# Moving the decay differences of a gated recurrence from VectorE to GpSimd

## What was changed

`rec_diff` goes from VectorE's program to GpSimd's, where all sixteen calls stand one after the other behind the fetches of the adaLN weights for layer 0. The two operations of a level are the same. The wait on the buffer is coarser: before, a level waited for the scale of the level two before it; after, both levels of a pair wait for both scales of the pair before. Two numbers of the adaLN schedule in the FFN of layer 0 move by one step: the sums begin at step 4 and not 3, and one reduction stands at step 25 and not 24.

```diff
             for n in range(2 * KC, ADA_FFN1):
                 ada_load(n)
+
+            def rec_diff(half, level):
+
+                E, G, Gk = rE[:, level % 2], rG[half], rGk[half]
+                pool.wait_ge(s["r_G"], half + 1)
+                if LEVELS * half + level > 2:
+                    pool.wait_ge(s["r_q"], LEVELS * half + (level - 1) // 2 * 2)
+                if level < LEVELS:
+                    h = gh(level)
+                    v = lambda y: y.rearrange("p (b two h) -> p b two h", two=2, h=h)
+                    mid = v(G)[:, :, 0, h - 1:h].to_broadcast([P, 1024 // (2 * h), h])
+                    pool.tensor_tensor(v(E)[:, :, 0, :], mid, v(Gk)[:, :, 0, :], ALU.subtract)
+                    i = pool.tensor_tensor(v(E)[:, :, 1, :], v(G)[:, :, 1, :], mid, ALU.subtract)
+                else:
+                    v = lambda y: y.rearrange("p (h t n) -> p h t n", t=2, n=P)
+                    end = v(G)[:, :, 0, P - 1:P].to_broadcast([P, 4, P])
+                    pool.tensor_tensor(v(E)[:, :, 0, :], end, v(Gk)[:, :, 0, :], ALU.subtract)
+                    i = pool.tensor_copy(v(E)[:, :, 1, :], v(G)[:, :, 1, :])
+                i.then_inc(s["r_D"], 1)
+
+            for half in range(2):
+                for level in range(1, LEVELS + 1):
+                    rec_diff(half, level)
...
-            def rec_diff(half, level):
-
-                E, G, Gk = rE[:, level % 2], rG[half], rGk[half]
-                dve.wait_ge(s["r_G"], half + 1)
-                if LEVELS * half + level > 2:
-                    dve.wait_ge(s["r_q"], LEVELS * half + level - 2)
...
                 for scale in scales:
                     rec_scale(*scale)
-                for half, o in products_at(step + 1):
-                    if o >= 2:
-                        rec_diff(half, o - 1)
                 if step == 14:
...
-    late = {3: [6], 12: [7], 17: [8], 18: [9], 24: [10]}
+    late = {3: [6], 12: [7], 17: [8], 18: [9], 25: [10]}
...
-    first, last, n0, n1 = (3, 28, ADA_FFN0, ADA_FFN1) if f == 0 else (3, 18, ADA_FFN1, 2 * ADA_BLOCKS * KC)
+    first, last, n0, n1 = (4, 28, ADA_FFN0, ADA_FFN1) if f == 0 else (3, 18, ADA_FFN1, 2 * ADA_BLOCKS * KC)
```

## What the kernel has to compute

```python
def hgrn2_mixer(h, w_in, w_out, gnorm_gain, lower_bound):
    proj = h @ w_in
    q, f, i, g = jnp.split(proj, [HGRN_FWD, 2 * HGRN_FWD, 2 * HGRN_FWD + D_MODEL], axis=-1)
    q = jax.nn.silu(q.astype(jnp.float32))
    fg = lb + (1.0 - lb) * jax.nn.sigmoid(f.astype(jnp.float32))
    logf = jnp.log(fg)
    kin = 1.0 - fg
    ...
        G = jnp.cumsum(gq, axis=2)
        diff = G[:, :, :, None, :] - G[:, :, None, :, :]
        decay = jnp.exp(jnp.where(tri, diff, -jnp.inf))
        A = jnp.einsum('bhtk,bhsk,bhtsk->bhts', qq, kq, decay)
        o = jnp.einsum('bhts,bhsv->bhtv', A, vq) + jnp.einsum('bhtk,bhkv->bhtv', qq * jnp.exp(G), state)
```

## The kernel as it stood

| | |
|---|---|
| time, median of 3 runs | 838.95 us (838.82 to 839.56) |
| profiled execution | 838.95 us, span 836.9 us |
| PE busy | 818.4 us (98%) |
| DVE (VectorE) busy | 604.7 us (72%) |
| ACT (ScalarE) busy | 436.9 us (52%) |
| POOL (GpSimd) busy | 64.6 us (8%) |
| mean granted TensorE clock | 0.999 |

### One profiled run, no edit

How to read it: one execution, slowest core, us unless ns; L and a number is a source line. 1 busy time by engine, 2 the same in 40 slices (tenths; PEclk the granted TensorE clock), 3 DMA queues, 4 the chain that set the end, 5 groups by cost and what they waited for, 6 DMA issues and landing times.

```text
span 836.9 us, 12202 instructions
## 1 busy us (share of the span) xinstructions
PE 818.4 (98%) x4864; PEld 670.3 (80%) x4864; DVE 604.7 (72%) x771; ACT 436.9 (52%) x565; POOL 64.6 (8%) x122
## 2 busy tenths in 40 slices
PE   7899999999999999999999999999999999999998
PEld 3678889888888887887788888878778888887886
DVE  1787797798788786777676876899979666545544
ACT  5366454455455565433344375897686544334421
POOL 3010111111111000021111000000010000000000
PEclk9999999999999999999999999999999999999999
DMA  9998878888877545898888845443445477766521
GB/s 318 368 355 267 294 238 256 266 261 255 269 250 254 188 151 184 280 316 290 293 271 284 292 168 196 152 148 108 153 153 188 164 231 226 248 200 187 167 99 51
DMA packets 122140, 189.06 MB, mean 226 GB/s; under 512 B 5715, under 2 KB 91080, under 8 KB 122084
## 3 DMA queue, kind: packets, MB, share of 16 engines
q1 hardware_dynamic: 109828, 146.10, 53.6%
q0 software_dynamic: 12256, 42.18, 14.7%
HBM read 187.18 MB, written 1.09 MB: 225 GB/s over the span
## 4 chain that ended last, share of the span: by engine, by line
PE 78%; DVE 10%; ACT 4%; issue 4%; DMA 3%; SPq 1%; DVEq 0%; ACTq 0%
PE bank L497 67%; DMA arena<-in_ada_w_dram 2%; DVE wlo L1454 2%; PE bank L745 2%; PE bank L773 2%; PE bank L726 1%; PE bank L890 1%; PE bank L754 1%; PE bank L581 1%; DVE wlo L1462 1%; DVE arena L1885 1%; ACT whi L1027 1%; DVE arena L1599 1%; DVE acc L1475 1%; PE bank L534 1%
## 5 line engine op out<-in xcount | busy, mean ns | idle before, releaser
L1454 DVE TENSOR_TENSOR wlo<-raw,whi 128x2048 fp32r<-128x2048 f32 x119 | 271.7, 2287 | 38.1 <-ACT whi L1027 37.8
L1027 ACT ACTIVATE whi<-raw 128x2048 fp32r<-128x2048 f32 (+1 forms) x125 | 235.7, 1888 | 24.3 <-DMA raw<-in_attn_w_qkv_dram 15.0
L497 PE MATMUL bank<-whi,hT_hi 128*128 128x512 f32 (+1 forms) x728 | 195.2, 392 | 0.9 <-ACT hT_hi L1027 0.8
L497 PE MATMUL bank<-wlo,hT_hi 128*128 128x512 f32 (+1 forms) x752 | 193.4, 381 | 0.0
L497 PE MATMUL bank<-whi,hT_lo 128*128 128x512 f32 (+1 forms) x728 | 187.1, 381 | 0.0
L497 PEld LDWEIGHTS bank<-wlo,hT_hi 128*128 128x128 f32 x752 | 137.4, 188 | 27.8
L497 PEld LDWEIGHTS bank<-whi,hT_hi 128*128 128x128 f32 x728 | 129.3, 188 | 30.4 <-issue 7.7
L497 PEld LDWEIGHTS bank<-whi,hT_lo 128*128 128x128 f32 x728 | 132.7, 188 | 26.1
L1475 DVE SCALAR_TENSOR_TENSOR acc<-ada_w,cact,acc 128x1024 f32<-128x1024 f32 x80 | 102.3, 1279 | 8.9 <-DMA ada_w<-in_ada_w_dram 7.6
L1294 ACT ACTIVATE arena<-bank 128x256 f32<-128x256 f32 x44 | 14.5, 381 | 159.7 <-PE bank L497 159.7
L1812 DVE TENSOR_TENSOR arena<-bank,arena 128x256 f32<-128x256 f32 x44 | 16.6, 420 | 96.8 <-ACT arena L1294 96.8
(11 more groups left out here) (192 smaller groups left out, 750.6 us busy)
## 6 DMA issues: line engine op xcount, KB each, us to landing
raw<-in_ffn_w_dram SPq DMA_DIRECT2D x88, 512.0 KB, 4.9
ada_w<-in_ada_w_dram POOLq DMA_DIRECT2D x80, 512.0 KB, 4.9
raw<-in_attn_w_qkv_dram SPq DMA_DIRECT2D x60, 512.0 KB, 5.6
raw<-in_ffn_w_dram SPq DMA_DIRECT2D x22, 1024.0 KB, 5.0
raw<-in_hgrn_w_in_dram SPq DMA_DIRECT2D x16, 1024.0 KB, 5.4
arena<-in_ada_w_dram SPq DMA_DIRECT2D x16, 512.0 KB, 10.4
raw<-in_attn_w_qkv_dram SPq DMA_DIRECT2D x4, 1024.0 KB, 5.0
raw<-in_attn_w_out_dram SPq DMA_DIRECT2D x4, 1024.0 KB, 6.6
```

What stands on the lines that cost most here:

```text
L497: mm = nc.tensor.matmul(dst[t][c][:, 0:n], lhs[:, k0 + k, t * P:(t + 1) * P], w[:, k, c * 512:c * 512 + n], start=start and k == 0, stop=s ...
L1027: return nc.scalar.activation(dst, src, ACT.Copy)
L1454: nc.vector.tensor_tensor(wlo[:, m % RAW, :], raw[:, m % RAW, :], fp(hi_of(m)), ALU.subtract).then_inc(s["split"], 1)
```

## Timing with the edit

The kernel now needs 0.75% more time.

The changed kernel takes 845.89 us (844.59 to 846.48, 4 runs) against 839.25 us for the kernel before in the same measurement: a ratio of 1.0075, 95% interval 1.0056 to 1.0092, so 6.6 us slower.

The account below looks back on a forecast made before the run. TensorE was taken to bound the whole kernel. Getting back half of its 3.2 us idle time, some 1.5 us, with nothing counted for the adaLN sums, gave 837.5 us, range 835.6 to 843.

Parts of the forecast that it names:

- The shifted adaLN sums: FFN of layer 0: TensorE is always fed there, so moving the sums was counted as nothing.
- The price of a difference on GpSimd: Decay levels: 1.1 us for 512 columns, between a floor of 0.49 us and an estimated ceiling of 1.46 us.
- Half of TensorE's idle time back: Decay levels, recurrent layer: of TensorE's 3.2 us idle in 76 us, some 1.5 us would be saved.
- a chain of differences, exponential and scale on GpSimd's side: Between pairs of scaled queries: four differences 4.4 us, exponential 0.61, scale 0.69; about 6 us, against 7.5 us before.
- little more than now: Same stretch with VectorE's 2.29 us split fitted in: about 8.2 us, judged barely above the existing 7.5 us.
- The rival at 845 us: Decay levels: 1.46 us per difference, GpSimd and VectorE blocking each other, six level steps losing about 1 us each; chance 0.3.
- a chain of 9.4 us: Slower case with mutual blocking: 5.8 + 2.3 + 1.3 us for differences, split, and exponential with scale.

## Looking back

### Why the prediction was wrong

The main cause of the 6.6 us is not the move to GpSimd but one number in the adaLN schedule, which puts a reduction one step later. With that number changed and nothing else, the kernel took 842.79 us against 838.94 (ratio 1.0048). With one copy of 0.16 us moved in VectorE's order, and nothing else, the changed kernel went from 6.6 us over the kernel before (845.89 us) to 2.4 us over it (841.31 us). The differences on GpSimd with the old schedule took 841.76 us against 838.94 (ratio 1.0036). Alone, the two parts cost 3.9 and 2.8 us.

**The shifted adaLN sums, counted as nothing because TensorE is always fed in that layer.** This step failed, and it was the largest. That TensorE is always fed before the change says that every wait in that layer ends in time there; it does not say by how much. The late start of the sums was indeed worth nothing (839.13 us against 838.94). The later reduction was not a sum but a chain: TensorE reduces and, two steps later, turns (transposes) the result, VectorE copies it out of its bank, and TensorE needs that bank at step 28 of the FFN. One step later, the copy fell into a step in which VectorE first waits for the SiLU of that step's own product, and TensorE stood still for 2.85 us. With the copy ahead of that wait the stop was gone.

**The clock.** No term stood for it. In the profiled run of the changed kernel the matmuls behind the stop took 1.56 and 1.91 us for four instead of 1.07, and the granted clock was 0.72 over 6 us; later, 0.75 over 4 us and 0.91 over 8 us, an estimated 1.7 us lost each time. Of the 6.9 us by which its span is longer, 2.85 is the stop, 3.4 the two stretches of lower clock, and 0.6 the recurrent layer. Neither stretch can be laid to the stop for certain. In the run with the later reduction alone the same 2.85 us stop was followed by full-speed matmuls, and that run had its two stretches at 36 to 44 and 524 to 532 us. The later stretch also stood at 520 to 528 us (0.69 and 0.88) in a run with the differences on GpSimd and the old schedule, in which TensorE had no idle time from 440 to 480 us. What decides it is left open here. Such stretches of 1.7 us each are a likely reason why the runs with the later reduction alone spread from 841.34 to 846.26 us, but only one of those runs has a trace.

**The price of a difference on GpSimd, 1.1 us.** It was right where nothing stands against it: with fills in the place of the splits, 1.03 to 1.29 us, and 1.52 to 1.53 us for the first operation of the two lowest levels. With VectorE's split beside it the same instruction took 3.1 to 3.5 us, and with a fill in the place of the split 1.11 us. That two instructions of these kinds exclude each other is what the Trainium skill (SBUF — State Buffer, in "Who interferes with whom") states: the second input of a VectorE instruction comes through a read interface that GpSimd's reads share. By that rule a fill has no input and does not collide, and the trace agrees, with 1.11 us beside 3.35.

**Half of TensorE's idle time back, some 1.5 us.** This failed in its sign: the differences on GpSimd alone cost 2.8 us. The prediction compared a chain of differences, exponential and scale on GpSimd's side, 6 us or 8.2 us with a split in it, with 7.5 us before, and called 8.2 "little more than now". By its own numbers that is 0.7 us more for each of six pairs of levels, some 4 us, and not a gain. The size was about right: four differences in a row took 6.8 us (592.01 to 598.82) where the sum had 4.4, or 6.7 with a split in between, and an exponential and a scale, itself slowed from 0.69 to 1.44 us beside a difference, come on top, while TensorE needs a pair of levels every 7 us in the second half. The 7.5 us was also not the time of that chain. The last of its differences had ended at 595.49 in the kernel before; the exponential stood in ScalarE's order behind two small operations that waited for VectorE's sums of squares (ended at 598.88):

```profile
598.91 0.30 ACT L1052 ACTIVATE small<-small,eps 128x8 f32<-128x8 f32 x1 [7.12 <-DVE small L1916]
...
599.36 0.62 ACT L1314 ACTIVATE arena<-arena 128x512 f32<-128x512 f32 x1
```

So before the change the differences were ready 3.9 us early there, and the exponentials waited for differences for 3.5 us in all; with GpSimd they waited for them for 12.5 us. What the prediction left out altogether was the coarser wait. With each level waiting only for the scale two before it, the kernel took 839.91 us against 839.19, 0.7 us over in place of 2.8. By the medians most of the 2.8 us goes with that wait, by two traces in which TensorE comes some 1.5 us later to this layer than VectorE it saves 1.0 us; the share is open.

**The rival at 845 us, in which GpSimd and VectorE block each other.** Its time came within 1 us of the measured one and by luck: exclusion and a slow GpSimd were to cost 6 us, and the move to GpSimd costs 2.8. The exclusion itself is real, but a chain of 9.4 us against 7.5 is nearly 2 us a pair, of which the rival counted 1. With the differences alone moved, it missed by more than 3 us. A time that fits is no evidence for the mechanism that it was worked out from.

**The parts overlap.** In the changed kernel the recurrent layer adds only 0.6 us (77.3 us against 76.7, between the first level product and the product of the second half with the values), against 2.3 us when the differences were moved alone (79.0 us). In the changed kernel TensorE enters that layer 6.3 us late and VectorE only 4.7 us, because of the lower clock just before, so VectorE and GpSimd have 1.6 us more for the same work. With the later reduction alone the same can be seen without GpSimd: TensorE is 7.3 us late and VectorE 6.5, and the stretch takes 75.9 us, 0.8 less than before. Read this way, as an estimate, the recurrent layer gives back what the second stretch of lower clock took, and the schedule cost 2.85 + 1.7 = 4.6 us and the move to GpSimd 2.3, which is near what moving the copy gave back (845.89 us to 841.31). That is read from the starts in the traces and was not tried by itself.

### What to carry to other kernels

When an independent piece of work is shifted by a step in a static schedule, look at what each engine's own order puts in front of it in the new step: a copy of 0.16 us that stands behind a wait for the current product stopped TensorE for 2.85 us here. Before moving elementwise work to GpSimd, list what VectorE does at the same time; here a difference on GpSimd took 3.35 us beside a two-input split on VectorE and 1.11 us beside a fill, so the move freed VectorE's order but not the time. When the producer of a ping-pong buffer moves to another engine, keep its wait as fine as it was (0.7 us over the kernel before here, against 2.8 us with the coarser one).

### What was not expected of the hardware

A GpSimd difference of 512 columns took 1.03 to 1.53 us with fills in the place of VectorE's splits, 3.1 to 3.5 us beside a VectorE subtraction of 2048 columns, and 1.11 us beside a VectorE fill of the same size; the scale of 512 columns on VectorE took 0.69 us alone and 1.44 us beside a difference. Two kernels with the same 2.85 us stop of TensorE differed in the clock behind it: 0.72 of full speed over the next 6 us in one, full speed in the other; and a stretch of lower clock at about 520 to 532 us came with and without such a stop ahead of it.
